# Weight slots in pairs, cache copies moved, inverse deviations by exp(-ln/2), and three last tiles in a decoder layer

### Which function is being tuned?

```python
p = x @ w_in                               # columns: q | k | v | a | g
u = a * sigmoid(g)                         # GLU
o = dilated attention of q to k, v, patterns (128,1), (512,4), (2048,16), combined by denominators
c = silu(layer_norm(depthwise_conv31(u) + b_dw, ln_g, ln_b))
z = concat([o, c]) @ w_out
h = layer_norm(alpha * x + z)
y = layer_norm(alpha * h + square(relu(h @ w_up)) @ w_down)
# also returned: the new k, v rows, the last 30 rows of u, and the rolled caches
# (rows 8.. of cache_k and cache_v copied to rows 0.. of the outputs)
```

### What does the change do?

Seven edits:

1. Value weights go in pairs of slots (0,1) and (2,3), query weights through four slots. Slots 4 and 5 hold the value staging buffers (four instead of three) and a copy of GLU channel group 6, so that the taps of groups 6 and 7 alternate.
2. The sums and squares of groups 0 to 5 are placed in tiles 21 to 38 of the value stage; then come all remaining taps at once. The squares of 6 and 7 and the statistics are in the query stage, the swishes later and three at a time.
3. Cache copies 4 to 7 move from the value stage to feed-forward blocks 2 to 5. The mask load moves from the value stage to the query stage.
4. All inverse deviations are exp(-0.5 ln(var + eps)) on ScalarE, instead of a square root there and a reciprocal on VectorE.
5. In attention the sample heads come one unit earlier, and their loads are issued ahead of the output weights.
6. In the output projection tile 1 leads tile 2 by four column groups; its norm begins before the feed-forward.
7. The last block has tiles of 512, 328 and 192, a separate queue for the outputs, and norms ahead of outputs.

```diff
-    wseq_slot = [k % 6 for k in range(32)]
-    qs = [2, 0, 1]
+    wseq_slot = [k % 6 for k in range(24)] + [0, 1, 2, 3, 0, 1, 2, 3]
+    qs = [0, 1, 2, 3]
...
-    for pr in ((2, 3), (4, 5)):
+    for pr in ((2, 3), (4, 5), (6, 7)):
...
-        w_load(1)
+        if h < 6:
+            w_load(1)
...
+    kb.emit("act", lambda: act.copy(out=u6c.ap(), in_=u_ext.ap()[:, 6, :]), reads=[u_t[6], ust_t], writes=[u6c_t])
...
     def ln_work(hp, tt):
-        if hp == 2:
-            for _ in range(2 if tt == 0 else 1):
-                if sqlist:
-                    q_accum(*sqlist.pop(0))
-                    conv_taps(1)
-            if tt == 16:
-                conv_taps(999, 6)
...
+        g = hp * 17 + tt
+        if 21 <= g < 39:
+            q_accum(*sqlist.pop(0))
+            if slist:
+                s_piece(*slist.pop(0))
+            if g % 2:
+                conv_taps(1)
+        if g == 39:
+            conv_taps(999)
+            for ch in (6, 7):
                 for q in range(3):
-                    s_piece(6, q)
...
+                    s_piece(ch, q)
...
-        cache_copies_part(4 + hp)
-        if hp == 0:
-            w_load(2)
-        if hp == 1:
-            w_load(1)
...
+        w_load(2)
...
-    def ln_sqrt_c(q):
+    def ln_rstd_c(q):
         t0, n = CT3[q]
...
+        kb.emit("act", lambda: act.activation(out=v, in_=v, func=AF.Ln, bias=eps_c.ap()[:, 0:1]),
                 reads=[Q1_t[q], eps_t], writes=[Q1_t[q]])
...
-        kb.emit("dve", lambda: dve.reciprocal(out=Q1.ap()[:, t0:t0 + n], in_=Q1.ap()[:, t0:t0 + n]),
+        kb.emit("act", lambda: act.activation(out=v, in_=v, func=AF.Exp, scale=-0.5),
...
-            if k >= 12:
-                for _ in range(4):
+            if k >= 15:
+                for _ in range(3):
                     if silu_q:
...
-    s_at = {3: 0, 4: 1, 6: 2, 7: 3, 9: 4, 10: 5, 12: 6, 13: 7}
+    s_at = {2: 0, 3: 1, 5: 2, 6: 3, 8: 4, 9: 5, 11: 6, 12: 7}
...
+            if h + 2 < 8:
+                sample_load(h + 2)
             if h < 6:
                 wo_load(1)
-            if h + 2 < 8:
-                sample_load(h + 2)
...
-    for dc in range(16):
-        for t in (1, 2):
...
+    for st in range(16 + LAG2):
+        for t, dc in ((1, st), (2, st - LAG2)):
+            if 0 <= dc < 16:
+                out_group(t, dc, XRL.index((t, dc // 2)))
+                ln_accum(t, dc, T3[t][0], 344)
...
+        elif st == 17:
+            drain_todo(99)
+            ln_stats(1, 344)
+            mixed_free(1)
+            todo += ln1_list(1)
...
+        if 2 <= b <= 5:
+            cache_copies_part(b + 2)
...
-    TL = [(0, 344), (344, 344), (688, 208), (896, 136)]
+    TL = [(0, 512), (512, 328), (840, 192)]
...
+    def norm_start(t):
+        t0, n = TL[t]
+        ln_stats(t, n)
+        for k2 in range(2):
+            for sub in (True, False):
+                for k in (2 * k2, 2 * k2 + 1):
+                    todo.append(lambda k=k, sub=sub: ln_op(t, k, t0, n, sub))
+        outs.extend([lambda c=c: ln2_out(t, c, t0, n) for c in range(16)])
...
             ln_accum(t, dc, t0, n)
-            drain_todo(2)
-        drain_todo(99)
...
+            drain_todo(1)
+            for _ in range(2):
+                if outs and not todo:
+                    outs.pop(0)()
+        while outs:
+            outs.pop(0)()
```

More of the change, by code:

```diff
@@ L257, in _build @@
     wseq += [KG + h for h in range(8)] + [VG + h for h in range(8)]
-    wseq_slot = [k % 6 for k in range(32)]
-    qs = [2, 0, 1]
+    wseq_slot = [k % 6 for k in range(24)] + [0, 1, 2, 3, 0, 1, 2, 3]
+    qs = [0, 1, 2, 3]
     wseq += [QG + h for h in range(8)]
-    wseq_slot += [qs[h % 3] for h in range(8)]
+    wseq_slot += [qs[h % 4] for h in range(8)]
     w_next = [0]
@@ L337, in tap @@
         o = cacc.ap()[:, ch, c0:c1]
-        i_ = u_ext.ap()[:, ch, c0 + j:c1 + j]
+        i_ = u6c.ap()[:, c0 + j:c1 + j] if ch == 6 else u_ext.ap()[:, ch, c0 + j:c1 + j]
+        ut = u6c_t if ch == 6 else u_t[ch]
         ts = [cacc_t[ch][q] for q in qs_]
         if j == 0:
-            for x in u_t[:ch // 2 * 2] + ([u_t[6]] if ch == 7 else []):
+            for x in (u_t[:7] if ch > 5 else u_t[:ch // 2 * 2]):
                 for d in x.alldeps():
@@ L345, in tap @@
                                                      scalar2=pch.ap()[:, ch, 31:32], op0=ALU.mult, op1=ALU.add),
-                    reads=[u_t[ch], ust_t, pch_t], writes=ts)
+                    reads=[ut, ust_t, pch_t], writes=ts)
         else:
@@ L349, in tap @@
                                                             op0=ALU.mult, op1=ALU.add),
-                    reads=[u_t[ch], ust_t, pch_t] + ts, writes=ts)
+                    reads=[ut, ust_t, pch_t] + ts, writes=ts)
     conv_q = []
@@ L362, in _build @@
                 conv_q.append((ch, j, 0, CE, Q3))
-    for ch in (6, 7):
-        conv_q += [(ch, j, 0, CE, Q3) for j in range(31)]
     def conv_taps(n, lim=99):
@@ L473, in _build @@
     k_dead = sum([k.alldeps() for k in kst_t], [])
-    vst = [at(TMP + i * 1024, [128, 256], F32) for i in range(3)] + [at(SL + 12288 + i * 1024, [128, 256], F32) for i in range(4)]
-    vst_t = [Tk("vst%d" % i, inherit=k_dead) for i in range(3)] + [Tk("vst%d" % i) for i in range(3, 7)]
-    vst_rot = Rot([0, 1, 2])
+    vst = [at(SL + 16384 + i * 1024, [128, 256], F32) for i in range(4)]
+    vst_t = [Tk("vst%d" % i, inherit=slot_t[4].alldeps()) for i in range(4)]
+    vst_rot = Rot([0, 1, 2, 3])
+    u6c = at(SL + 20480, [128, 1092], BF16)
+    u6c_t = Tk("u6c", inherit=slot_t[5].alldeps())
+    kb.emit("act", lambda: act.copy(out=u6c.ap(), in_=u_ext.ap()[:, 6, :]), reads=[u_t[6], ust_t], writes=[u6c_t])
     vscr_v = vscr_d.rearrange("(j p) n -> p j n", p=128)
@@ L480, in _build @@
     csq = [at(TMP + i * 9952, [128, 354], F32) for i in range(2)]
-    csq_t = [Tk("csq%d" % i, strict=True) for i in range(2)]
+    csq_t = [Tk("csq%d" % i, inherit=k_dead, strict=True) for i in range(2)]
     csq_rot = Rot([0, 1])
     Q1 = at(TMP + 1440, [128, CE], F32)
-    Q1_t = [Tk("Q1_%d" % q) for q in range(3)]
+    Q1_t = [Tk("Q1_%d" % q, inherit=k_dead) for q in range(3)]
     def q_accum(ch, q):
@@ L498, in q_accum @@
                     reads=[Q1_t[q], csq_t[si]], writes=[Q1_t[q]])
[L500 to L503, removed]
     sqlist = [(ch, q) for ch in range(6) for q in range(3)]
+    slist = [(ch, q) for ch in range(1, 6) for q in range(3)]
     def ln_work(hp, tt):
-        if hp == 2:
-            for _ in range(2 if tt == 0 else 1):
-                if sqlist:
-                    q_accum(*sqlist.pop(0))
-                    conv_taps(1)
-            if tt == 16:
-                conv_taps(999, 6)
-                for q in range(3):
-                    s_piece(6, q)
[L516 to L523, removed]
+        g = hp * 17 + tt
[8 more added lines that the diff above has]
+            for ch in (6, 7):
+                for q in range(3):
+                    s_piece(ch, q)
     for hp in range(4):
@@ L600, in ln_stats_c @@
                 reads=[bank_t[b2], csq_t[ci]], writes=[Q1_t[q]])
-    def ln_sqrt_c(q):
+    def ln_rstd_c(q):
         t0, n = CT3[q]
-        kb.emit("act", lambda: act.activation(out=Q1.ap()[:, t0:t0 + n], in_=Q1.ap()[:, t0:t0 + n],
-                                              func=AF.Sqrt, bias=eps_c.ap()[:, 0:1]),
+        v = Q1.ap()[:, t0:t0 + n]
+        kb.emit("act", lambda: act.activation(out=v, in_=v, func=AF.Ln, bias=eps_c.ap()[:, 0:1]),
                 reads=[Q1_t[q], eps_t], writes=[Q1_t[q]])
-    def ln_rec_c(q):
-        t0, n = CT3[q]
-        kb.emit("dve", lambda: dve.reciprocal(out=Q1.ap()[:, t0:t0 + n], in_=Q1.ap()[:, t0:t0 + n]),
+        kb.emit("act", lambda: act.activation(out=v, in_=v, func=AF.Exp, scale=-0.5),
                 reads=[Q1_t[q]], writes=[Q1_t[q]])
@@ L642, in _build @@
             k = h * 3 + ti
[L643 to L646, removed]
+            if k in (8, 9, 10):
+                q_accum(6, k - 8)
+                q_accum(7, k - 8)
+            if k == 12:
                 for q in range(3):
@@ L649, in _build @@
                 for q in range(3):
-                    ln_sqrt_c(q)
+                    ln_rstd_c(q)
                 for q in range(3):
                     ln_norm_c(q, ALU.subtract)
-                    ln_rec_c(q)
                     ln_norm_c(q, ALU.mult)
                 silu_q = [(q, ch) for q in range(3) for ch in range(8)]
-            if k >= 12:
-                for _ in range(4):
+            if k >= 15:
+                for _ in range(3):
                     if silu_q:
@@ L660, in _build @@
         w_load(1)
+        if h == 1:
+            mask_t = Tk("mask", inherit=sum([x.alldeps() for x in vst_t + [u6c_t]], []))
+            kb.dma("pool", [(masks.ap(), mask_d)], writes=[mask_t])
     cv_dead = sum([x.alldeps() for c in cacc_t for x in c], []) + sum([x.alldeps() for x in u_t + [ust_t]], [])
```

(80 more changed lines are left out.)

### What does the profiler show before the change?

One profiled execution on the slowest core, in us unless ns is written; L12 is line 12 of the kernel. 1 busy time (PEld: TensorE's weight loads), 2 busy tenths in 40 slices (PEclk: granted clock), 3 DMA queues, 4 the chain that ended last, 5 costly groups with the idle time before them and its releaser, 6 DMA issues.

```text
span 1695.5 us, 29805 instructions; the slowest of 8 cores (1672.5 to 1695.5 us)
## 1 busy us (share of the span) xinstructions
PE 1564.8 (92%) x11256; PEld 1068.5 (63%) x11256; DVE 807.7 (48%) x1131; ACT 489.3 (29%) x1076; POOL 213.0 (13%) x326
## 2 busy tenths in 40 slices
PE   3899999988878999979999999999999999999874
PEld 2566557875546666646666666666666666666564
DVE  0699999689724436671403304114032041144765
ACT  0101222242375633354031140220411302204555
POOL 2000000000002123501000000000000000003321
PEclk9999999999988999989999999999999999999987
DMA  9695775968179884915444444444444444440112
GB/s 144 94 159 106 151 153 117 161 139 182 30 112 148 149 167 104 196 25 112 75 76 76 75 75 76 75 76 75 77 75 76 75 79 76 78 78 3 67 68 67
DMA packets 85931, 167.32 MB, mean 99 GB/s; under 512 B 24048, under 2 KB 56208, under 8 KB 85280
## 3 DMA queue, kind: packets, MB, share of 16 engines
q0 software_dynamic: 47504, 114.54, 41.8%
q1 hardware_dynamic: 38288, 50.89, 12.2%
HBM read 258.67 MB, written 38.06 MB: 175 GB/s over the span
## 4 chain that ended last, share of the span: by engine, by line
PE 77%; DMA 9%; DVE 5%; ACT 4%; issue 3%; POOL 1%; SPq 0%; DVEq 0%; ACTq 0%; POOLq 0%
PE psb L324 74%; DMA sb<-winP 4%; DMA sb<-cvP 3%; DVE sb L981 2%; DMA sb<-vscr 1%; ACT sb L994 1%; DMA vs<-sb 1%; DVE sb L1093 1%; ACT sb L627 1%; DVE sb L619 1%; DMA vout<-sb 1%; PE psb L790 1%; POOL sb L120 1%; PE psb L759 0%; DVE sb L975 0%
## 5 line engine op out<-in xcount | busy, mean ns | idle before, releaser
L324 PE MATMUL psb<-sb,sb 128*128 128x344 bf16 (+5 forms) x9952 | 1421.3, 306 | 51.8 <-DMA sb<-winP 11.8
L324 PEld LDWEIGHTS psb<-sb,sb 128*128 128x128 bf16 x9952 | 970.5, 99 | 503.5 <-issue 61.4
L1093 DVE TENSOR_TENSOR sb<-psb,sb 128x344 f32<-128x344 f32 (+2 forms) x304 | 150.8, 496 | 474.6 <-PE psb L324 474.6
L348 DVE SCALAR_TENSOR_TENSOR sb<-sb,sb,sb 128x1062 f32<-128x1062 bf16 x240 | 304.4, 1319 | 5.2
L1070 ACT ACTIVATE sb<-psb 128x344 f32<-128x344 f32 (+2 forms) x200 | 88.7, 443 | 614.5 <-PE psb L324 614.3
L954 POOL TENSOR_TENSOR sb<-sb,sb 128x344 f32<-128x344 f32 (+2 forms) x105 | 92.6, 883 | 170.2 <-ACT sb L952 165.7
L1072 ACT ACTIVATE sb<-sb 128x344 bf16<-128x344 f32 (+2 forms) x200 | 95.7, 479 | 18.5 <-ACT sb L1070 0.2
L120 POOL DMA_DIRECT2D sb<-wupP x64 | 34.2, 534 | 379.5 <-PE psb L324 379.5
L120 POOL DMA_DIRECT2D sb<-wdnP x64 | 34.1, 533 | 361.9 <-PE psb L324 361.9
L952 ACT ACTIVATE sb<-sb 128x344 f32<-128x344 f32 (+2 forms) x105 | 46.2, 446 | 113.9 <-DVE sb L1031 69.4
L981 DVE TENSOR_TENSOR sb<-sb,sb 128x1376 f32<-128x1376 f32 (+2 forms) x56 | 78.6, 1463 | 0.0
(11 more groups left out here) (89 smaller groups left out, 586.1 us busy)
## 6 DMA issues: line engine op xcount, KB each, us to landing
sb<-wupP POOLq DMA_DIRECT2D x64, 512.0 KB, 5.2
sb<-wdnP POOLq DMA_DIRECT2D x64, 512.0 KB, 5.1
sb<-winP POOLq DMA_DIRECT2D x38, 512.0 KB, 11.8
sb<-xTP SPq DMA_DIRECT2D x24, 344.0 KB, 7.3
sb<-woutP POOLq DMA_DIRECT2D x16, 512.0 KB, 15.7
ks<-ck SPq DMA_DIRECT2D x8, 1020.0 KB, 11.4
vs<-cv SPq DMA_DIRECT2D x8, 1020.0 KB, 16.0
yT<-sb SPq DMA_DIRECT2D x32, 172.0 KB, 1.9
```

The costliest lines, as they stand in the source:

```text
L324: kb.emit("pe", lambda l=l, r=r, i=i: pe.matmul(out_ap, l, r, start=(i == 0), stop=(i == n - 1)), reads=extra_reads, writes=[bank_t[bank_i ...
L348: kb.emit("dve", lambda: dve.scalar_tensor_tensor(out=o, in0=i_, scalar=pch.ap()[:, ch, j:j + 1], in1=o, op0=ALU.mult, op1=ALU.add), reads ...
L1093: kb.emit("dve", lambda: dve.tensor_tensor(out=a, in0=ps, in1=a, op=ALU.add), reads=[bank_t[bi], at_], writes=[at_])
```

### How long did it take before?

| | before |
|---|---|
| time, median of 3 runs | 1695.77 us (1695.13 to 1699.31) |
| profiled execution's own time | 1696.63 us |
| span of its slowest core | 1695.5 us (cores: 1672.5 to 1695.5) |
| TensorE busy | 1564.8 us (92%) |
| VectorE busy | 807.7 us (48%) |
| ScalarE busy | 489.3 us (29%) |
| GpSimd busy | 213.0 us (13%) |

### What was expected?

TensorE was taken to bound the kernel, with only its idle time to win; gains of 10, 6, 9 and 18 us sum to 43, so 1695.8 - 43 = 1653 us, range 1638 to 1674.

### What happened to the run time?

The kernel now needs 2.8% less time.

| | before | after |
|---|---|---|
| median time | 1696.86 us (4 runs) | 1648.7 us (1647.19 to 1651.04, 4 runs) |
| ratio to before | | 0.9716, 95% interval 0.9699 to 0.9734 |
| span of the slowest core | 1695.5 us | 1646.2 us |
| spans of all cores | 1672.5 to 1695.5 us | 1632.8 to 1646.2 us |

The account below looks back on a forecast made before the run.

Parts of the forecast that it names:

- Where the time is: Whole kernel: TensorE busy 1564.8 of 1695.5 us, same work after; only idle time at four places can be won.
- The sum: Whole kernel: gains at the four places add to 43 us, 1695.8 to 1653 us.
- Value and query stage: Value and query phase: waits for weight pieces and for ScalarE's swishes behind VectorE's normalization shrink; gain 10 us.
- The mechanism of the end: End of value and query phase: swishes wait for VectorE's normalization; without three 2.36 us reciprocals norms end some 9 us earlier.
- the statistics at about 425 us: Value and query phase: about 53 taps left after the squares, 75 us at 1.42 each; statistics nearly as before (428).
- the 7.6 us wait for a piece: Value and query phase: TensorE waits 7.6 us at a stretch for a weight piece; VectorE sets the end.
- Attention: Attention: cache-value waits cost 10.8 us; loads issued ahead of output weights, copies gone from its approach; gain 6 us.
- Output projection to feed-forward: Entry of feed-forward: two tiles' normalizations at once cost 10.5 us; one tile leading hides nearly all; gain 9 us.
- Last block: Last block: three tiles, fewer narrow matmuls, norms ahead of stores; wider last tile gives back some 3 us; gain 18 us.
- The strongest way to the other side: Taps delay statistics 15 us, wide tile's norms stall another 15, copies delay feed-forward weights 20; about 1700 us; slower 0.03.

### Why was the prediction right, and which of its steps were not?

**The main cause.** No single edit makes the 48 us, but the largest is the inverse deviation as exp(-ln/2). Put alone on the kernel before it brought 17.8 us (1696.04 to 1678.26); taken out of the kernel after it cost 17.4 us (1648.7 to 1666.09). VectorE is under half busy over the span, but at three places TensorE waits for its layer norms, and there the reciprocals count. Ahead of attention three of 2.36 us stretched the normalization from 18.6 to 26.0 us and TensorE's wait from 12.7 to 20.1 us.

The rest was won by other edits. Some of them were undone alone in the kernel after, and the stage they act on was measured as a mean of eight cores:

| stage, us | gained | reciprocals back | another part undone |
|---|---|---|---|
| value stage to attention | 15.7 | 7.4 | cache copies back in the value stage: 6.9 |
| output projection and feed-forward | 9.7 | 4.6 | tiles 1 and 2 in step: 5.3 |
| last block and its end | 21.9 | 9.6 | old order of norms and outputs: 8.0; four tiles: 3.5 |
| attention | -2.7 | | not tried alone |

Within their stages the parts add up to 45.3 us, where these stages gained 47.3 and attention lost 2.7. A stage whose code was not touched repeated within 0.8 us in these kernels, attention alone scattered (126.9 to 130.3 us), so each of these costs is real in its stage. The whole times do not confirm the sum: by their ratios the five kernels with a part undone lost 30 us together, each known to 4 to 8 us, and only the reciprocals' loss is clear of that. Where the rest goes is open. On the slowest core the gain is some 3 us more (48) than on the mean core (44.8).

**Where the time is** (TensorE bounds the kernel and does the same work after the change, so only its idle time can be won, at four places). The places were right: the full blocks 1 to 6 of the feed-forward took 672.0 us before and 671.9 after. That only idle time can be won was not. On the mean core TensorE's idle time fell by 28.2 us (123.0 to 94.8), and its busy time by 16.6 (1562.0 to 1545.4): 9.8 of these in the last block, of which the fewer narrow matmuls make 2.4 (with four tiles again it was busy 122.6 us there instead of 120.2), and 4.8 in the query stage, with the same 396 matmuls. Core 0 between 382 and 420 us, before, then after (us, TensorE, its loads, VectorE, ScalarE and GpSimd busy, clock, DMA):

```profile
382.00:420.00 38.00, 30.71 (x191) 19.57 (x189) 34.91 (x34) 8.80 (x25) 2.64 (x5) 0.91 0.93 166
```

```profile
382.00:420.00 38.00, 38.00 (x254) 25.39 (x253) 27.75 (x35) 12.23 (x28) 3.69 (x7) 1.00 0.79 143
```

Before, with 7.3 us idle, a matmul took 161 ns in the mean at a mean granted clock of 0.91; after, with none, 150 ns at 1.00. A wait that is taken away gave back more than itself here.

**The sum.** It was near, 43 us forecast and 44.8 measured on the mean core, and partly by luck: attention was 8.7 us worse than its term, the other three were 5.7, 0.7 and 3.9 us better.

**Value and query stage, forecast -10 us, measured -15.7.** The mechanism of the end was right: swishes wait for VectorE's normalization, and without reciprocals it ends 7.4 us sooner. The step that failed is the one that put the statistics at about 425 us, held by VectorE's 53 remaining taps at 1.42 us each. They took 65.57 us, 1.24 us each, because they now alternate between two channel groups. 1.42 us was the price of a tap that follows another on the same accumulator. On core 0 the statistics ran at 415 us where TensorE's order has them, with VectorE ready 2 us earlier. The 428 us of before, which the forecast compared with, is of the slowest core; the mean of the eight was 416.4 us before and 412.7 after. With VectorE no longer last, late weights would have counted: with the copies back, a query piece landed after 20.8 us instead of 7.9, TensorE waited 9.6 us on one core, and the query matmuls took 66.6 us instead of 59.7. The forecast saw the 7.6 us wait for a piece and let it vanish behind VectorE. The new slots, the places of the squares and the alternating taps were not undone alone. But the way to attention took 196.8 us with the exponential alone, and 196.8 us with the whole change except the moved copies: they brought nothing there as long as the copies stood in the value stage.

**Attention, forecast -6 us, measured +2.7.** This term was wrong. The loads of a sample head go out one unit earlier, but the head is used one unit earlier too, so the distance stayed, and the order against the output weights did not shorten the landing: 17.8 us in the median after the change, 16.2 before, on core 0 of each. TensorE still waited 14.4 us for them (12.7 before). Whether the stage really lost 2.7 us stays open: with the very same code in attention it took between 126.9 and 130.3 us in the kernels with the change, and 127.6 in the kernel before, 130.4 there with the exponential alone. The edit was not tried by itself.

**Output projection to feed-forward, forecast -9 us, measured -9.7.** Right in size and in half of its reason. Starting one tile's norm early is worth 5.3 us; the other 4.6 come from the reciprocals, which the forecast had not counted here.

**Last block, forecast -18 us, measured -21.9.** The size was near, the reason right only in part. The forecast estimated 26 us idle before the last matmul and 18 after it; the mean core had 30.0 and 13.8. It named VectorE's norms and reciprocals as what holds up the evictions, and hoped for fewer tiles, fewer narrow matmuls, and norms ahead of stores, with no price for each but the 3 us of a wider last tile. With four tiles again the block and its end were only 3.5 us longer and the kernel as fast (1648.65 us). Three tiles save a norm phase, but a norm of 512 columns is longer: the four multiplications and four subtractions took 2282 ns each. And the last tile is wider. The order of side work was worth 8.0 us: norms first put all eight large norm operations beside the up groups, while the old order left half of them among the down groups, which need VectorE for their evictions. Half of the 8.0 us was idle time of TensorE, the other half that the same matmuls took longer. The reciprocals were worth 9.6, more than their own 6.9 us. Of the 9.6 only 1.0 us is TensorE's own busy time, 6.6 are idle time in the block and 2.1 come after the last matmul; so a lower clock explains little of it. In this block the granted clock is lower where TensorE is idle more:

```profile
1554.00:1600.00 46.00, 38.09 (x274) 26.42 (x272) 35.44 (x41) 27.38 (x53) 14.05 (x16) 0.98 0.25 92
1600.00:1633.00 33.00, 22.47 (x230) 20.94 (x230) 23.70 (x42) 19.76 (x49) 9.97 (x16) 0.86 0.24 83
```

These are windows of the kernel after, core 0, with the same columns as above. Where TensorE is busy 22.47 of 33 us its mean clock is 0.86, between the two levels of 1.2 and 2.4 GHz.

**The strongest way to the other side** (late statistics, a wide tile's norms, copies delaying feed-forward weights) did not come. The copies did land in a crowd. They were placed in blocks 2 to 5, but none of them waits for anything, so SyncE issued all eight as soon as the last input tile was asked for. The timeline of the kernel after, SyncE's queue, core 0:

```profile
683.55 0.33 SPq L120 DMA_DIRECT2D sb<-xTP  x1
683.93 0.66 SPq L120 DMA_DIRECT2D ks<-ck  x1
684.63 0.59 SPq L120 DMA_DIRECT2D vs<-cv  x1
...
690.39 0.75 SPq L120 DMA_DIRECT2D vs<-cv  x1
```

A down piece issued between 680 and 760 us then took 54.8 us in the median to land, against 5.1 over the whole kernel, and TensorE had no wait on a weight there: the ring of 16 pieces is that far ahead. The input tile landed after some 17 us, at 701 us, and held up one eviction, but TensorE lost at most 0.7 us: with the copies back in the value stage, and so without the burst, these stages were that much shorter.

**ScalarE's side of the exchange.** The logarithm and the exponential cost two short passes (0.6 and 0.5 us) for one square root, and no table load more: the load before the logarithm (1.28 us) stands where the one before the square root stood. By the Trainium skill, "ScalarE: Activation LUTs", section "Table sets: the hidden batching unit", logarithm and exponential are in one set, square root and exponential in two. The trace agrees: with the square root there is one load more, of 1283 ns, at the first layer norm behind attention, and none there with the exponential.

### What carries over to other kernels?

Look for slow operations of a half-idle engine where another engine waits for its chain, and move them to an engine that is idle just then: 2.36 us on VectorE became 0.5 us more on ScalarE, and three of them were worth 7.4 us. Cut a trace at the same events on all cores before and after, and undo edits one at a time: totals scatter by 3 us here, while a stage with unchanged code repeats within 0.8 us and so shows 4 us plainly. Say of a sum over stages whether the whole times bear it out; here they do so only in part. And read TensorE's busy time before and after as well as its idle time: with fewer waits the same matmuls took less time here. Where a piece of work is put in the program only matters if its queue waits for something there.

### What did the hardware show that I had not expected?

Two accumulating operations of VectorE in a row on the same accumulator follow each other at 1.42 us (12.76 us for 9), on alternating accumulators at 1.24 us (42.08 us for 34), though each is recorded with about 1.32 us. In the program each tap waits, by a semaphore, for the last write of its own accumulator. The kernel before shows both in its own timeline, core 7:

```profile
260.75 42.08 DVE L348 SCALAR_TENSOR_TENSOR sb<-sb,sb,sb 128x1062 f32<-128x1062 bf16 x34
...
303.88 12.76 DVE L348 SCALAR_TENSOR_TENSOR sb<-sb,sb,sb 128x1062 f32<-128x1062 bf16 x9
```

The first run stands where two channel groups alternate, the second where one group is alone. Both runs could have been read before the forecast; only the slow one was.
